# A hybrid attention and expert layer on eight cores: clearing, bias load and a reciprocal placed elsewhere among the adaLN updates

**Profiler page.** One profiled execution on the slowest core, in us unless ns is written; L12 is line 12 of the kernel. 1 busy time (PEld: TensorE's weight loads), 2 busy tenths in 40 slices (PEclk: granted clock), 3 DMA queues, 4 the chain that ended last, 5 costly groups with the idle time before them and its releaser, 6 DMA issues.

```text
span 1273.7 us, 9882 instructions; the slowest of 8 cores (1251.8 to 1273.7 us)
## 1 busy us (share of the span) xinstructions
PE 979.4 (77%) x4153; PEld 443.0 (35%) x4153; DVE 426.6 (33%) x708; ACT 107.0 (8%) x227; POOL 156.6 (12%) x191
## 2 busy tenths in 40 slices
PE   0569899899999099689989765766777777777774
PEld 0223337454433033235466222213333333333331
DVE  2370054543223311031312101365444343443333
ACT  1421001110000100122101002010000000000000
POOL 1000000100000000000000000005322322232310
PEclk9969999899999599889999997996998989998898
DMA  8998767789989767868666998888999999999996
GB/s 260 335 311 273 256 215 281 279 301 308 327 297 321 260 229 257 284 208 298 253 240 224 319 345 299 279 314 278 344 341 328 338 346 332 338 340 330 340 342 241
DMA packets 47261, 376.13 MB, mean 295 GB/s; under 512 B 5344, under 2 KB 10096, under 8 KB 12144
## 3 DMA queue, kind: packets, MB, share of 16 engines
q0 software_dynamic: 26528, 192.97, 44.1%
q1 hardware_dynamic: 20400, 181.63, 42.1%
q10 hardware_dynamic: 288, 0.88, 0.2%
HBM read 374.94 MB, written 0.52 MB: 295 GB/s over the span
## 4 chain that ended last, share of the span: by engine, by line
DMA 60%; PE 26%; DVE 7%; issue 2%; SPq 2%; ACT 1%; POOL 1%; ACTq 0%; POOLq 0%; DVEq 0%
DMA u<-peer_u,idx 25%; DMA a_raw<-ada 16%; PE ps L800 8%; DMA w<-ada 5%; DVE acc L530 4%; PE ps L926 4%; PE ps L842 4%; DMA w<-wo 3%; DMA v<-peer_v,idx 2%; DMA w<-wq 2%; PE ps L1047 2%; DMA mask<-mask 2%; DVE u L758 1%; DMA w<-ckv 1%; PE ps L1075 1%
## 5 line engine op out<-in xcount | busy, mean ns | idle before, releaser
L758 DVE SCALAR_TENSOR_TENSOR u<-u,ps 128x1024 f32<-128x1024 f32 x128 | 151.5, 1219 | 226.7 <-DMA u<-peer_u,idx 217.5
L1190 PE MATMUL ps<-h_hi,ident_r 128*128 128x512 f32 x256 | 124.7, 487 | 99.2 <-DVE u L758 95.8
L530 DVE SCALAR_TENSOR_TENSOR acc<-a_raw,c,acc 128x2048 f32<-128x2048 f32 x48 | 112.9, 2351 | 167.2 <-DMA a_raw<-ada 166.8
L1200 PE MATMUL ps<-v,wz 128*64 128x512 f32 x512 | 132.2, 638 | 6.9 <-DMA v<-peer_v,idx 6.8
L926 PE MATMUL ps<-w,x_kv 128*128 128x512 f32 x192 | 93.3, 623 | 32.3 <-ACT val_end L349 31.7
L1190 PEld LDWEIGHTS ps<-h_hi,ident_r 128*128 128x128 f32 x256 | 53.4, 208 | 182.6 <-DVE u L758 170.0
L1191 PE MATMUL ps<-h_lo,ident_r 128*128 128x512 f32 x256 | 112.6, 440 | 0.0
L882 PE MATMUL ps<-x_kv,w 128*128 128x448 f32 x256 | 100.2, 551 | 5.3 <-ACT ckv_tok L323 5.3
L270 POOL DMA_INDIRECT u<-peer_u,idx x64 | 60.0, 938 | 278.4 <-DVE idx L726 188.7
L813 PE MATMUL ps<-w,csilu 128*32 128x256 f32 x512 | 44.9, 514 | 55.8 <-DMA w<-ada 55.8
L800 PE MATMUL ps<-w,h_own 128*64 128x512 f32 (+1 forms) x384 | 85.0, 586 | 0.0
(11 more groups left out here) (244 smaller groups left out, 753.9 us busy)
## 6 DMA issues: line engine op xcount, KB each, us to landing
a_raw<-ada POOLq DMA_DIRECT2D x48, 1024.0 KB, 7.8
w<-ada SPq DMA_DIRECT2D x16, 2048.0 KB, 14.6
w<-gate SPq DMA_DIRECT2D x16, 2048.0 KB, 11.0
w<-wo SPq DMA_DIRECT2D x8, 2048.0 KB, 14.5
w<-wq SPq DMA_DIRECT2D x8, 2048.0 KB, 14.0
w<-ka SPq DMA_DIRECT2D x8, 1024.0 KB, 8.0
w<-qa SPq DMA_DIRECT2D x4, 2048.0 KB, 12.4
w<-va SPq DMA_DIRECT2D x8, 1024.0 KB, 12.6
```

The source lines that it names most:

```text
L530: dve.scalar_tensor_tensor(M.acc[:, s, :], M.a_raw[:, u % A_SLOTS, :], M.c1[:, k:k + 1], M.acc[:, s, :], ALU.mult, ALU.add).then_inc(a_use ...
L758: dve.scalar_tensor_tensor(rows, rows, 1.0, psf[:, 512 * b:512 * b + 1024], ALU.mult, ALU.mult, accum_out=M.dots[:, t, j:j + 1]).then_inc( ...
L1190: pe.matmul(out, pick, M.h2_hi[:, j, :], start=True, stop=False)
L1200: last = pe.matmul(ps[half(h), j, :], M.wz[:, t, :], v_slot[t % V_SLOTS][:, at:at + 512], start=(t == 0), stop=(t == OWN - 1))
```

**Old kernel.**

| | us |
|---|---|
| time, median of 3 runs | 1281.17 (1280.33 to 1288.4) |
| profiled execution, span of the slowest core (core 5) | 1273.7 |
| spans of the eight cores | 1251.8 to 1273.7 |
| PE busy | 979.4 (77%) |
| DVE busy | 426.6 (33%) |
| ACT busy | 107.0 (8%) |
| POOL busy | 156.6 (12%) |
| DVE line 530 (the 48 updates): busy, idle before | 112.9, 167.2 (166.8 on the loads of a_raw) |

**Task.**

```python
mod = (silu(c) @ w_ada + b_ada)           # six vectors of 2048: sh1, sc1, gt1, sh2, sc2, gt2
h = rms(x, g_pre_mix) * (1 + sc1) + sh1   # hc the same for the context, with c_ctx
qa, ka, va, cq, ckv, kpe, ga, gb = split(h @ w_in)
# branch A: 16 heads x 64, 8 rows x 16 columns window, bias rpb, mask -1e30 outside, softmax over window + context
s_lat = where(mask, qa @ ka.T * NA_SCALE + bias, -1e30)
# branch B: latent attention, keys and values from rms(ckv, g_kv), queries from rms(cq, g_q) @ w_q_b, rotary on 64 dims
y = (sigmoid(ga) * (oa @ w_branch_a) + sigmoid(gb) * (ob @ w_branch_b)) @ w_out
x = x + gt1 * rms(y, g_post_mix)
h2 = rms(x, g_pre_ffn) * (1 + sc2) + sh2
x = x + gt2 * rms(peer(h2), g_post_ffn)   # 128^2 experts: top 16 for each of 8 heads, rows of u and v gathered
```

**Patch.** Four things: the updates ahead of the latent norm's reciprocal are 5 instead of 16; GpSimd's clearing of qz stands behind the eleventh filler issue instead of the last; bias and mask get memory of their own at the end and are loaded by SyncE with the constants, ahead of the first weight unit; and VectorE adds the mask to the bias after the fifth update instead of ahead of the attention.

```diff
--- before.py
+++ after.py
@@ -73,7 +73,8 @@
         "qb": 3072, "wkn": 4096, "wv": 4096, "wa": 4096, "wb": 4096, "wo": 4096, "wq": 4096, "gt2": 4096}
 
 ADA2 = 48
-ADA2_EARLY = 16
+ADA2_EARLY = 5
+ADA2_CLEAR = 10
 ADA2_FROM = 15
 A_SLOTS = 2
 N_VEC = 58
@@ -116,7 +117,8 @@
     kv_at = region(ckv_at, ("ckv_tok", [P, NCH, RANK], F32), ("ckvT", [P, NRC, TC], F32), ("kpT", [P, TC], F32))
     x_at = region(kv_at, ("kT", [P, PAIRS, NKV], F32), ("val", [P, 3, 1024], F32), ("val_end", [P, 2, 256], F32))
     rest_at = region(x_at, ("x_kv", [P, KD, NKV], F32))
-    region(rest_at, ("x_rest", [P, KD, TC - NKV], F32))
+    end_at = region(rest_at, ("x_rest", [P, KD, TC - NKV], F32))
+    region(end_at, ("bias", [P, PAIRS, BAND], F32), ("mask", [P, BAND], F32))
 
 
     region(kv_at, ("sq", [P, 2, TC], F32), ("xsum", [P, TC], F32), ("xroot", [P, TC], F32), ("xrs", [P, TC], F32),
@@ -128,8 +130,7 @@
            ("qpe_t", [P, 2, MPAIRS, 32], F32), ("qpT", [P, MPAIRS, P], F32))
 
     vec_at = region(x_at, ("oaT", [P, PAIRS, OWN], F32), ("obT", [P, 8, OWN], F32), ("sg", [P, 2, 2, 512], F32))
-    assert rest_at >= region(vec_at, ("bias", [P, PAIRS, BAND], F32), ("mask", [P, BAND], F32), ("na_p", [P, 2, NKV], F32),
-                             ("na_pT", [P, 2, 4, P], F32))
+    assert rest_at >= region(vec_at, ("na_p", [P, 2, NKV], F32), ("na_pT", [P, 2, 4, P], F32))
 
     region(kv_at, ("q_abs", [P, MPAIRS, NRC, P], F32), ("ml_p", [P, 2, TC], F32), ("ml_pT", [P, 2, NCH, P], F32),
            ("olat", [P, 2, NRC, P], F32))
@@ -227,6 +228,8 @@
             sp.dma_start(M.x_rest[:, :, :], a["xT"][:, :, NKV:TC]).then_inc(x_ld, 16)
             for name in ("ident", "ones", "halves", "iota", "vecs", "own_rope", "key_rope"):
                 sp.dma_start(m[name][:], a[name]).then_inc(const_ld, 16)
+            for name in ("bias", "mask"):
+                sp.dma_start(m[name][:], a[name]).then_inc(na_ld, 16)
             for n, (name, i) in enumerate(UNITS):
                 if n >= W_SLOTS:
                     sp.wait_ge(unit_done, n - W_SLOTS + 1)
@@ -256,8 +259,9 @@
                 if u >= A_SLOTS:
                     pool.wait_ge(a_used, u - A_SLOTS + 1)
                 pool.dma_start(M.a_raw[:, u % A_SLOTS, :], a["ada2"][u]).then_inc(a_ld[u % A_SLOTS], 16)
-            pool.wait_ge(unit_done, done("kpe", 0))
-            pool.memset(M.qz[:, :, :, :], 0.0).then_inc(qz_zero, 1)
+                if u == ADA2_CLEAR:
+                    pool.wait_ge(unit_done, done("kpe", 0))
+                    pool.memset(M.qz[:, :, :, :], 0.0).then_inc(qz_zero, 1)
 
             pool.wait_ge(a_used, ADA2)
             for u in range(GT2_DVE):
@@ -369,9 +373,6 @@
             act.wait_ge(unit_done, done("qb", 2))
             act.activation(M.qn[:, :], ps[:, 5, :], ACT.Copy).then_inc(qb_ok, 1)
             v_copy(1)
-
-            act.dma_start(M.bias[:, :, :], a["bias"]).then_inc(na_ld, 16)
-            act.dma_start(M.mask[:, :], a["mask"]).then_inc(na_ld, 16)
 
             def gate_copy(b):
                 act.wait_ge(unit_done, done("gate", 4 * b + 3))
@@ -534,6 +535,9 @@
             dve.wait_ge(acc_ld, 16)
             for u in range(ADA2_EARLY):
                 ada2(u)
+            dve.wait_ge(na_ld, 32)
+            dve.tensor_tensor(M.bias[:, :, :], M.bias[:, :, :], M.mask[:, :].unsqueeze(1).to_broadcast([P, PAIRS, BAND]),
+                              ALU.add).then_inc(bm_ok, 1)
             dve.wait_ge(ckv_root_ok, 1)
             dve.reciprocal(M.ckv_rs[:, 0:NCH], M.ckv_root[:, 0:NCH]).then_inc(ckv_rs_ok, 1)
 
@@ -588,9 +592,6 @@
                 dve.wait_ge(rinv, n)
                 dve.tensor_scalar(p, p, M.rinv[:, col:col + 1], None, ALU.mult).then_inc(probs, 1)
 
-            dve.wait_ge(na_ld, 32)
-            dve.tensor_tensor(M.bias[:, :, :], M.bias[:, :, :], M.mask[:, :].unsqueeze(1).to_broadcast([P, PAIRS, BAND]),
-                              ALU.add).then_inc(bm_ok, 1)
             dve.wait_ge(bm_ok, 1)
             for s in range(PAIRS + 2):
                 if s < PAIRS:
```

**Forecast.** TensorE was to stand from near 445 us until VectorE's late query norm's reciprocal: up-projection +25 us, mask's wait -15.9, net +9, so 1290 us, 1276 to 1301 in 8 of 10 cases.

**After the run.** Slower: a run takes 1.2% more time than it did.

The changed kernel took 1300.1 us (median of 21 runs) against 1285.38 for the kernel before beside it: ratio 1.0117, 95% interval 1.0098 to 1.0136, that is 15 us slower. In six of the changed kernel's runs, and in some of the other's, cores ran at a lower granted clock and took longer, and the ratio compares the remaining runs alone.

A forecast was written before the change was run, and what follows sets the result against it.

The forecast's parts named there:

- the sum: Whole kernel: +25 us at the query up-projection less 15.9 at the mask, net +9, giving 1290 us.
- The two waits that go: TensorE's 31.7 us at the fifth value unit and 15.9 us ahead of the first attention transposes both go.
- The price of the missing updates: VectorE's filler: about 8 instead of 16 updates done at 238 us; eight paid later at 4.9 us each.
- Nothing is caught up: Filler stream, 300 to 410 us: DMA engines 0.87 to 0.98 busy, so none of the missing updates is regained there.
- The start: Kernel start: bias and mask, 0.88 MB at about 300 GB/s, go ahead of the first weights: +3 us.
- The step that missed: Query norm's reciprocal on VectorE: from 461.4 to 503.6 us; query up-projection from 480.2 to near 505, +25.
- The mask: First attention transposes on TensorE: their wait for the mask goes, -15.9 us.
- The other side: Filler stream catches up while TensorE stands; only +3 and -15.9 remain, 1268 us; faster by over 1% given 0.12.

**Why the prediction was nearly right: the stand is the cause, and two terms of the delay were too small.**

The forecast was 1290 us, 1276 to 1301, and the changed kernel took 1300.1, at the upper edge; 4 of the 10 us between them are the kernel before, which took 1285.38 us in these runs and 1281.17 in those the sum began with. The times within the kernels given below are medians over the eight cores of one profiled execution of each, unless a single trace is named.

**The main cause.** The kernel is slower because VectorE, which takes its instructions in order, now waits for the latent norm's root (20.0 us) and for the key unit (15.8 us) after 5 of its 48 filler updates instead of after 16. Both filler slots stay full meanwhile, GpSimd issues no load, and the DMA engines fall to a share of 0.06 (208 to 224 us; 0.78 before). Eight updates are missing when it goes on, and all of them stand ahead of the query norm's reciprocal, for which TensorE then waits 64.7 us. With 16 updates put back ahead, and all else of the change kept but for the clearing, which stood eight issues later and held up nothing, the kernel took 0.986 of the time before (0.982 to 0.990) instead of 1.0117, some 33 us less. With the 5 updates ahead as the only change, the kernel before took 1.0236 (1.0194 to 1.0279), some 30 us more. The two ratios multiplied give 1.0093, which agrees with the change's 1.0117 within their intervals: the parts add up. With only the key rotation put back behind 16 updates, which cut the stand to 21 us, the changed kernel took 1.0024 (0.9976 to 1.0072).

The Trainium skill, "TensorE: Matmul & The Clock Gate", section "Architectural detail: the array is 16× 32×32, not 1× 128×128", states that ScalarE's and VectorE's queues are strictly first in, first out; the trace agrees: two loaded updates stood behind the rotation and ran, at 226.55 us, straight after it.

**The two waits that go.** Said: the 31.7 us at the fifth value unit and the 15.9 us ahead of the first attention transposes go. Right: neither is in the changed kernel's waits. But the first was worth little, as TensorE only reaches the next wait sooner. With 16 updates kept ahead, clearing and bias moved together gave 18 us (ratio 0.986), of which bias and mask moved alone gave 13 (ratio 0.9895). What is left for the clearing, 5 us, is within the intervals; in the traces the up-projection came 10 us earlier with the clearing moved too (470.1 against 480.0).

**The price of the missing updates.** Said: eight, at 4.9 us, 39 us. Measured between the changed kernel and that with 16 ahead, medians over the cores: 42.5 us at the sixteenth update and 36.5 at the query norm's reciprocal. Right in size. "Nothing is caught up" was nearly so in the sum, 6 of 42.5 us, but not step by step: between the same two kernels the lag was 59.7 us at the 43rd update (469.3 against 409.6) and 37.2 at the last (489.4 against 452.2). From 418 us on, the weights that TensorE was free to ask for fell on earlier updates in the changed kernel; then TensorE stood, and the updates came every 4.4 us.

**The start.** Said: 0.88 MB of bias and mask ahead of the first weights cost 3 us. In the four kernels that load them there (the changed one and three variants), the fifth update ended 3.4 to 5.3 us later than before (182.6 to 184.5 against 179.2).

**The step that missed** is the time of the query norm's reciprocal: it was put 42 us later, from 461.4 to 503.6, and came 48.6 us later in the median of the cores, so that the up-projection came 33.4 us later instead of 25. Between the slowest cores, from which the sum was made, it was 47.1 and 30.0 us. The sum had the stand and 3 us for the start, but took all else of the stream as it was in the kernel before. With 16 updates ahead, clearing and bias moved, the reciprocal was already 12.1 us later than before (468.3 against 456.2). Of these, 5.9 came with bias and mask alone, where the sum had 3. The other 6.2 came with TensorE no longer held at the value unit, for which the sum had nothing: SyncE then asks for one more value unit and two units of the query up-projection from 418.6 us on instead of 459.0 (slowest cores' traces), and they compete with the updates (from 410 to 446 us the changed kernel's DMA share is 0.98, at 332 GB/s, against 0.76 and 259 before). With that, the last five updates took 42.6 us, against 32.5 in the kernel with bias and mask alone moved. The eight updates themselves were put slightly too high, at 39 us for 36.5. How these 12 us divide rests on one profiled execution of each kernel and is uncertain by some us.

The Trainium skill, "DMA: Bandwidth & Descriptors", section "Specifications", gives about 358 GB/s as what the HBM grants one core; the trace agrees: 332 GB/s at a share of 0.98, and 346 in the highest of the 40 slices of the changed kernel's page, each 32.5 us long.

**The mask.** Said: the 15.9 us that the attention's first transposes waited for the mask go. Measured: of the 33.4 us by which the up-projection came later, 19.4 were left at the first bias add of the attention, so 14.0 were given back.

**The sum.** 25 us later at the up-projection less 15.9 at the mask gave +9 us; 33.4 − 14.0 gives +19 at the attention's start, and the timed ratio says +15. In the variants, too, the first bias add moved against the kernel before much as the time did: 17.1 us earlier with 16 updates ahead and all else changed (18 us faster), 9.7 us earlier with bias and mask alone (13 faster), 31.8 later with the 5 updates alone (30 slower), 2.4 earlier with the rotation put back (ratio 1.0024). The profiled executions of the two kernels differ by 28 us in the median of the cores' spans. That of the kernel before, with a span of 1273.7 us, is shorter than each of the 21 runs beside the changed kernel, so part of the 28 us is this one execution; the 9 us that appear behind the attention's start aren't shown to be the change's.

**The other side.** Named as the strongest way not to be slower: with TensorE standing, the updates come so fast that the stream catches up. They do come faster, every 4.4 us from 446 to 494 us, but eleven of them haven't begun when TensorE comes to stand, and these alone take 48 us. In the kernel before with 5 updates ahead as its only change, the last five came 11 us quicker than before; in the changed kernel 6 of the 42.5 us came back in all.

**What to carry to other kernels.**

An in-order engine that carries a filler stream must not meet a wait whose producer ends later than its place in the stream: before an early result is moved ahead of filler, read from the trace when its inputs are ready, and leave that many filler units ahead of it; here the inputs were ready at about 208 and 224 us, and the kernel before made eight more updates up to then at no cost to TensorE. A wait taken from the critical engine is worth only what lies between it and the next wait on the same stream: 31.7 us went, and some 5 to 10 came of it. Idle time of the DMA engines early in a stream was not got back here in stages where they were 0.9 to 1.0 busy.

**What the runs showed of the hardware.**

After its stand of 64.7 us, with the granted clock at 0.50 to 0.51 (1.2 of 2.4 GHz) in the windows from 446 to 510 us, TensorE began the up-projection at the lower level: on TensorE's timeline of the changed kernel the first group of four matmuls took 1.98 us, the third 1.04. The kernel before paid the same at its own stand of 31.7 us: six matmuls of the value unit took 5.33 us right behind it and 2.84 later.

```profile
510.84 1.98 PE L940 MATMUL ps<-w,cqT 128*64 128x512 f32 x4 [0.70 <-issue]
...
515.67 1.04 PE L940 MATMUL ps<-w,cqT 128*64 128x512 f32 x4
```

Two 1 MB slots, refilled as VectorE frees them, moved 241 GB/s when almost nothing else ran (446 to 494 us, share 0.68; one weight load had been issued at 444.6), against 332 GB/s at a share of 0.98 with the weights' stream beside them. The filler alone didn't fill the DMA engines in this kernel: from 452 to 494 us a load took 6.1 us (median) from issue to landing, and the next into its slot is issued only when VectorE has used it. So each missing update costs 4.4 us even with TensorE standing.
